# Sixteen projection and gate blocks of a layer: 520 tokens as 512 and 8 columns in place of 260 and 260

**Profile.** One profiled execution on the slowest core, in us unless ns is written; L12 is line 12 of the kernel. 1 busy time (PEld: TensorE's weight loads), 2 busy tenths in 40 slices (PEclk: granted clock), 3 DMA queues, 4 the chain that ended last, 5 costly groups with the idle time before them and its releaser, 6 DMA issues.

```text
span 2947.4 us, 56830 instructions
## 1 busy us (share of the span) xinstructions
PE 2798.5 (95%) x23802; PEld 2620.5 (89%) x23802; DVE 1480.7 (50%) x1411; ACT 1026.4 (35%) x1153; POOL 1120.6 (38%) x352
## 2 busy tenths in 40 slices
PE   6999999999799899999899999999997989999997
PEld 6999999965499899999899999998654989999996
DVE  4444346725676644433544432656256765444335
ACT  4333223312364234332333332332124633333222
POOL 3555344211033345544435544332201333554432
PEclk9999999997999999999999999999888999999998
DMA  3232233246622222222322222324465222222221
GB/s 136 86 100 78 89 120 103 83 134 197 201 87 86 77 96 85 95 79 83 106 69 97 88 80 88 129 88 130 138 179 181 72 86 74 99 86 90 80 94 65
DMA packets 119392, 304.60 MB, mean 103 GB/s; under 512 B 14930, under 2 KB 24914, under 8 KB 118738
## 3 DMA queue, kind: packets, MB, share of 16 engines
q1 hardware_dynamic: 119250, 302.57, 31.7%
HBM read 291.08 MB, written 11.44 MB: 103 GB/s over the span
## 4 chain that ended last, share of the span: by engine, by line
PE 83%; DVE 6%; DVEq 5%; issue 3%; SPq 2%; ACT 2%; POOL 1%; DMA 0%; ACTq 0%; POOLq 0%
PE ps L587 61%; PE ps L630 12%; DVEq L1601 3%; PE ps L783 1%; PE ps L665 1%; PE ps L670 1%; SPq L398 1%; SPq L396 1%; DVE Hl L1930 1%; PE ps L932 1%; DVE tb L1510 1%; PE ps L866 1%; PE ps L885 1%; PE ps L689 1%; DVE mx L1815 1%
## 5 line engine op out<-in xcount | busy, mean ns | idle before, releaser
L1435 POOL TENSOR_TENSOR wlo<-raw,whi 128x2048 fp32r<-128x2048 f32 (+1 forms) x224 | 949.6, 4239 | 1447.7 <-ACT whi L1138 1447.5
L587 PE MATMUL ps<-Hh,whi 128*128 128x260 f32 x3456 | 695.0, 283 | 40.2 <-DVE Hl L1117 22.6
L587 PE MATMUL ps<-Hl,whi 128*128 128x260 f32 x3456 | 694.2, 282 | 0.0
L587 PE MATMUL ps<-Hh,wlo 128*128 128x260 f32 x3456 | 692.8, 282 | 0.0
L1138 ACT ACTIVATE whi<-raw 128x2048 fp32r<-128x2048 f32 (+1 forms) x224 | 395.7, 1766 | 687.1 <-PE ps L587 615.1
L587 PEld LDWEIGHTS ps<-Hh,whi 128*128 128x128 f32 x3456 | 530.9, 189 | 42.8 <-issue 41.2
L587 PEld LDWEIGHTS ps<-Hl,whi 128*128 128x128 f32 x3456 | 533.6, 189 | 0.0
L587 PEld LDWEIGHTS ps<-Hh,wlo 128*128 128x128 f32 x3456 | 532.6, 189 | 0.0
L1510 DVE TENSOR_TENSOR tb<-tb,ta 128x520 f32<-128x520 f32 x88 | 346.8, 3941 | 203.0 <-ACT ta L1138 202.6
L587 PE MATMUL ps<-Gh,whi 128*128 128x260 f32 x1408 | 284.3, 283 | 6.7 <-POOL Gl L1449 6.7
L1138 ACT ACT_TABLE_LOAD x168 | 215.5, 1283 | 215.2 <-PE ps L587 143.2
(11 more groups left out here) (269 smaller groups left out, 3460.8 us busy)
## 6 DMA issues: line engine op xcount, KB each, us to landing
raw<-in_ffn_up SPq DMA_DIRECT2D x176, 512.0 KB, 4.3
raw<-in_ffn_down SPq DMA_DIRECT2D x128, 352.0 KB, 3.3
kb<-in_cache_k SPq DMA_DIRECT2D x128, 256.0 KB, 3.1
kb<-in_cache_v SPq DMA_DIRECT2D x128, 256.0 KB, 3.0
raw<-in_w_in SPq DMA_DIRECT2D x56, 512.0 KB, 4.4
raw<-in_w_gate SPq DMA_DIRECT2D x32, 512.0 KB, 4.4
raw<-in_w_ab SPq DMA_DIRECT2D x16, 512.0 KB, 4.2
raw<-in_w_o SPq DMA_DIRECT2D x16, 512.0 KB, 4.2
```

Of the source, the lines that this page charges most:

```text
L587: last = nc.tensor.matmul(ps[:, bank + 2 * m + c, 0:HT], w, x[:, k0 + k, c * HT:(c + 1) * HT], start=starts and k == 0 and n == 0, stop=st ...
L1435: nc.gpsimd.tensor_tensor(wlo[:, p, 0:cols], raw[:, p, 0:cols], whi[:, p, 0:cols].bitcast(F32), ALU.subtract).then_inc(split_done, 1)
```

**Timings so far.**

| | before |
|---|---|
| median of 3 runs | 2,954.18 us |
| profiled execution, its own time | 2,949.22 us |
| span in the profile | 2,947.4 us |
| TensorE busy, matmuls (PE) | 2,798.5 us, 95%, 23,802 instructions |
| TensorE busy, weight loads (PEld) | 2,620.5 us, 89%, 23,802 instructions |
| VectorE (DVE) busy | 1,480.7 us, 50% |
| GpSimd (POOL) busy | 1,120.6 us, 38% |
| ScalarE (ACT) busy | 1,026.4 us, 35% |
| share of L630 in the chain that ended last | 12% |
| mean granted TensorE clock | 0.97 |

**Reference program.**

```python
h = rmsnorm(x, w['norm_mix'])               # 520 tokens x 1024
u = h @ w['w_in']
dn_qkv, dn_z, dn_b, dn_a, da_q, da_k, da_v, gate_a, gate_b = split_in(u)
...
m = jax.nn.sigmoid(gate_a) * (ya @ w['w_a']) + jax.nn.sigmoid(gate_b) * (yb @ w['w_b'])
x = x + m @ w['w_o']
```

**Modification.** In `block_low` the two token parts c are columns 0 to 512 and 512 to 520 in place of 0 to 260 and 260 to 520. Bank 2m then holds 512 columns and bank 2m + 1 holds 8. The evictions in `low_u` and `gate_half`, one operation over both banks before, become two, of 512 and of 8 columns; the second signals. The other matmuls of the kernel keep their halves of 260.

```diff
@@ block_low
                         for t, (w, x) in enumerate(((h, Hh), (h, Hl), (l, Hh))):
-                            for c in range(2):
-                                last = nc.tensor.matmul(ps[:, 2 * m + c, 0:HT], w, x[:, k, c * HT:(c + 1) * HT],
+                            for c, (t0, t1) in enumerate(((0, SEQ), (SEQ, T))):
+                                last = nc.tensor.matmul(ps[:, 2 * m + c, 0:t1 - t0], w, x[:, k, t0:t1],
                                                         start=k == 0 and t == 0, stop=k == KD - 1 and t == 2)
@@ low_u
-                        TT(halves(U[:, u + m, :]), pair(2 * m), halves(R[:, :]), ALU.mult).then_inc(evac if m else half_evac, 1)
+                        TT(U[:, u + m, 0:SEQ], ps[:, 2 * m, :], R[:, 0:SEQ], ALU.mult)
+                        TT(U[:, u + m, SEQ:T], ps[:, 2 * m + 1, 0:NSEQ], R[:, SEQ:T], ALU.mult).then_inc(evac if m else half_evac, 1)
@@ gate_half
-                    TT(halves(sg[:, j % 2, 2 * (j // 2) + m, :]), pair(2 * m), halves(R[:, :]), ALU.mult
-                       ).then_inc(evac if m else half_evac, 1)
+                    x = sg[:, j % 2, 2 * (j // 2) + m, :]
+                    TT(x[:, 0:SEQ], ps[:, 2 * m, :], R[:, 0:SEQ], ALU.mult)
+                    TT(x[:, SEQ:T], ps[:, 2 * m + 1, 0:NSEQ], R[:, SEQ:T], ALU.mult).then_inc(evac if m else half_evac, 1)
```

**Estimate beforehand.** The prediction took TensorE to bound the kernel where the change acts: 1,536 pairs going from 0.24 to about 0.345 us add about 160 us to 2,954 us, with nothing else shorter, giving 3,112 us, range 3,020 to 3,140.

**After the run.** Run time went up by 5.5%.

The kernel with 512 and 8 columns takes 3,112.48 us (median of 4 runs, 3,111.68 to 3,119.56), beside 2,952.06 us for the kernel before in the same series: a ratio of 1.0551, 95% interval 1.0526 to 1.0576, or 160 us more.

What follows compares the result with a forecast made beforehand.

Steps and rivals of the forecast that it cites:

- 161 us for the pairs: Blocks at L630: a pair of matmuls goes from 0.24 to about 0.345 us; 1,536 pairs add about 160 us.
- TensorE is the limit in these blocks, and VectorE has slack, so a second eviction stays hidden: Blocks at L630: waits run through matmuls alone; VectorE idles 5.07 us before a 0.70 us eviction, hiding one more.
- The long matmul at 0.225 us: Blocks at L630: the 512-column matmul takes 0.12 us x 512/260 less a fixed part, about 0.225 us.
- The short one at 0.12 us: Blocks at L630: the 8-column matmul takes what the next weight load takes, 0.11 to 0.13 us, say 0.12.
- The estimate from the lengths of the loads: Weight loads at L630: 0.83 ns a column, so some 107 ns of a 128-column load can't be compressed.
- Nothing else on the path gets shorter: Rest of the kernel's path: no other stretch gets shorter, so nothing is set against the pairs' 160 us.
- the load would be hidden two deep: Rival at L630: weights load so fast or far ahead that pairs stay near 0.24 us, kernel 2,954 us; within 0.2%: 0.04.
- a load of rounded weights would cost half as much: Case between, at L630: such a load holds TensorE 0.065 us, pair 0.29 us, kernel about 3,030 us; no chance of its own.

**Why the prediction was right.**

The forecast was 3,112 us, with 3,020 to 3,140 as its range; 3,112.48 us was measured. The mechanism was right. That the total agrees to 1 us is luck: the forecast had 161 us for the pairs, which took 153.6, and it left out terms that come to 8 us more.

**Main cause.** Each matmul has a load of its own of 128 columns of weights, and TensorE works on that load while the matmul just ahead of it streams. Under 260 columns of tokens (0.12 us) it fits. Under 8 columns it doesn't, and the engine waits for the weights of the next long matmul. With only the weights of the long matmuls narrowed from 128 to 32 columns, and each matmul's token columns and count kept, the kernel fell from 3,112 to 2,989.5 us; with the weights of the short ones narrowed in the same way it stayed at 3,115.5 us. A pair of matmuls costs 0.340 us where it cost 0.240, and 1,536 pairs make 153.6 us of the 160 (in blocks of 48 pairs: 16.34 us in place of 11.54).

**TensorE is the limit in these blocks, and VectorE has slack, so a second eviction stays hidden: right, but for one wait.** With the evictions in two operations and the matmuls in halves of 260 the kernel took 2,953.67 us, ratio 1.0002 to the kernel before. But the chain did not run through the matmuls alone: early in the projections of each layer TensorE sat idle for about 2.5 us until VectorE had evicted a half of U, right ahead of 96 matmuls in 11.74 us that the forecast counted as bound by TensorE alone. A second eviction costs nothing even so, as that time shows.

**The long matmul at 0.225 us, which is 0.12 x 512/260 = 0.236 us "less a fixed part": too low.** With nearly all short matmuls left out, matmuls of 512 columns followed each other every 0.233 us. The fixed part that was saved is 0.003 us and not 0.011.

**The short one at 0.12 us: too high.** It is 0.107 us. The row that it was read from, 32 matmuls of two columns in 4.24 us, included a stretch at a lower clock: the windows of the kernel before show 1.00 to 626 us and 0.73 after, while in the changed kernel the same 32 ran at 1.00 throughout and took 3.66 us in the chain, 0.114 us each. Two windows of the kernel before, then the chain of the changed one:

```profile
624.00:626.00 2.00, 2.00 (x20) 1.00 0.00 0
626.00:628.20 2.20, 2.20 (x17) 0.73 0.00 0
```

```profile
658.58 3.66 PE ps L838 x32
```

The estimate from the lengths of the loads, 0.83 ns a column and 107 ns for 128, was the better one. The page "TensorE: Matmul & The Clock Gate" of the Trainium skill, section "LDWEIGHTS (loading the stationary operand)", gives the time of a load in ns as its columns of weights divided by 1.2, by estimate 0.107 us for 128. The trace agrees: the slot with 8 columns took 0.107 us. The two errors of size, 0.008 us too little for the long matmul and 0.013 us too much for the short one, left 0.345 us for a pair against 0.340.

**Nothing else on the path gets shorter, and nothing is added for what gets longer: not so, and the two nearly cancel the error of the pairs.** Shorter: TensorE's waits for U in the projections, 5.0 us over both layers, are gone, as the slower blocks give VectorE the time. Longer: three half blocks ran at 1.2 GHz from end to end. At the start of each layer's gates TensorE comes out of 6.05 us of idle time at that clock. Before, it kept pace there with VectorE, which makes the low part Hl of the activations; with the longer pairs it did not, and the stretch from the first Hl to the end of that half block took 20.2 us in place of 14.8, 3.0 us more than the steady difference of 2.4 a half block. With that half block alone back at 260 and 260 the stretch took 14.7 us in one layer and 16.1 in the other. In the second layer's projections a half block behind small matmuls took 15.15 us in place of 8.11. Together this is 13.0 us more and 5.0 less; smaller differences in other stages are not separated.

**The other outcomes.** That the load would be hidden two deep, and the time stay at 2,954 us, and that a load of rounded weights would cost half as much, giving 3,030 us, both fell: the load behind the short matmul is paid for in full, 0.107 us. That a matmul of few columns has a price of its own, whatever is loaded behind it, fell as well: with the next load narrowed to 32 columns its slot was about 0.029 us. Columns and load do not add up either: with the cut at 384 and 136 columns the short slot was 0.111 us, and the kernel took 3,010.6 us.

**What to carry to other kernels.**

Count a matmul with its own weight load as the longer of its token columns and the load of the next one's weights, here 0.455 ns a column of tokens against 0.107 us for 128 columns of weights; by estimate these meet at about 235 columns. If a token axis is a little longer than what one matmul can take, cut it in pieces of equal length, all above that: 260 and 260 took 2,954 us, 384 and 136 took 3,011 us, 512 and 8 took 3,112 us for the same sums. When a price is read from a row, look at the granted clock of that very stretch first.

**What the runs showed of the hardware.**

At a granted clock of 1.00 a matmul took 0.455 ns a column with 512 columns and 0.458 to 0.462 with 260, so a fixed part is hardly there.

The clock did not come back under pairs of 512 and 8 columns, although TensorE was busy all the time. In three kernels (the changed one, the one with the short matmuls' weights narrowed, and the one with the first gate half block at 260 and 260) nine half blocks of such pairs ran at 0.50 from end to end, in 15.15 or 15.49 us, at 0.64 us a pair, and full clock came only with or behind the four matmuls of 260 columns that follow. With matmuls of 260 columns in that place the clock was back 2.7 us after the first of them (7 us in the kernel before, with a wait in between), and with the 512 columns alone, nearly all short matmuls left out, after 2.9 us. Why the short matmuls hold it down is not shown. A stretch can change its limit with this: at 1.2 GHz the pairs of 260 still kept up with VectorE's 7.07 us for four chunks of Hl, and the pairs of 512 and 8 did not.

The number of such half blocks is not the same in each execution. In the projections the trace of the changed kernel has one, that of the kernel with the short matmuls' weights narrowed has two, and each costs 7.0 us.
